# Order in which the sparse experts of an eight-core MoE layer are computed: by falling load, or from both ends of the load order in turn

## The chip, the cores and the metric

One Trainium2 chip, one program on its 8 cores, one launch. Each core computes half of the tokens of one of four sequences (2048 tokens of its own) and talks to no other core. The metric is the device time in microseconds of the slowest core.

## The reference

One encoder layer on x of 4 x 4096 x 1024, depth 1: two kinds of attention, an output projection, then a mixture of experts, and a last norm. The part that matters here, cut:

```python
def _hier_moe(h, ...):
    g_w, g_idx = lax.top_k(softmax(h @ wg_r + bg_r), 1)      # 1 of 4 groups
    top_v, top_i = lax.top_k(logits_of_that_group, 2)         # 2 of its 4 experts
    weights = g_w * softmax(top_v)
    y = 0
    for e in range(16):
        a = silu(h @ w_gate[e]) * (h @ w_up[e])                # 1024 -> 512
        y = y + combine[:, e:e+1] * (a @ w_down[e])            # 512 -> 1024
    return y
x = x + y;  out = rmsnorm(x)
```

So each token goes to two experts, and each core has 4096 pairs of token and expert to compute.

## The kernel before, in words

**Stages.** Projections and norm, differential attention, forgetting attention, output projection with routing, sparse experts, combination with the last norm. While the attention runs, GpSimd copies the experts' weights as bf16 into three DRAM scratches (`wg_scratch`, `wu_scratch`, `wd_scratch`). Only the expert stage and the tables ahead of it are touched here.

**Rank and room.** Each core counts how many of its tokens go to each expert and orders the experts by that count: `order_experts` (from L1166) makes `rho`, an expert's rank (0 is the most loaded), and with it `byrho`, a 16 x 16 matrix that is 1 where the expert belongs to place r. It compares `rho` with the sixteen constants `iota16`, columns 338 to 353 of the table `rk` (L1812), so place r is rank r. From `byrho` come the rows of the weights of place r (`widx`), the tiles of each expert (`tile_of`, from FIRST and TILES), and the check that no count is over its room (`room_left`, from ROOM). If one is, the flag `ovf` sends all engines into a dense branch in which every expert computes every token.

The room of each place is fixed when the program is built: `ROOM` (L19), 512 rows for the first and 224 for the last, 5056 rows in all. `TILES` are its tiles of up to 128 rows (46 in all), `FIRST` and `ROW` the running sums. All loops of the stage are unrolled over r = 0 to 15 and use these lists, so the lists set the shape of every matmul.

**TensorE** (`sparse_pe`, from L1558). For place r: the remaining three of the four gate and up groups (`gate_up(r, ft)`, each twice 8 matmuls over ROOM[r] columns, in `pe_gate_up`), with the turns of the token tiles of place r+1 in between (`turns` gives one tile ahead of ft 1, one ahead of ft 2, all others ahead of ft 3); then group 0 of place r+1; then the down groups of place r, 8 matmuls of 512 columns for each tile, however few rows the tile has. A turn is 8 transposes of a token tile (L1566). The turned tile is copied by VectorE into `xgT` (L1523), which all groups of a place wait for.

**VectorE and ScalarE.** ScalarE does SiLU of the gate bank (L1359) and VectorE multiplies it with the up bank (L1364). The down results are evacuated in halves, VectorE one (L1544), ScalarE the other (L1503), into one of 8 result buffers (`NYB`); for tile t both wait until the scatter of tile t-8 has landed.

**GpSimd** (`sparse_pool`, from L1446) issues all transfers of the stage in program order on its one queue, each an indirect DMA: for place r the token tiles (`token_rows`, L950; each waits until the tile four before it is turned), the gate and up weights (`weights`, L943; waits until place r-2 has ended its gate and up groups), the results of place r-3 (L1459, into `ys_scratch`), and the down weights (waits for the down groups of place r-2). Gate, up and down weights have two buffers each, 1 MB a buffer. In the rows `s_wg`, `s_wgb`, `s_wu`, `s_wub` are the gate and up buffers, `s_wdb` the down buffers, `s_xg` the token tiles, `s_Otok` the result buffers.

**Combination.** After the last scatter has landed, GpSimd reads `ys_scratch` back, 1 MB for each of 16 token tiles (L1488), into the six weight buffers; VectorE adds the two weighted results to x (L1552) and scales the norm (L1405), ScalarE squares (L1395), and SyncE stores the output.

Of the kernel before, what the change touches and what calls it, by code (L numbers as in the profile page):

```python
# [15 lines left out]
LAM_INIT = 0.8 - 0.6 * 1.0  # L16
NEXP = 16
CAP = 512
ROOM = [512, 448, 448, 384, 384, 352, 320, 320, 288, 288, 288, 256, 256, 256, 224, 224]  # L19
TILES = [(n + 127) // 128 for n in ROOM]  # L20
FIRST = [sum(TILES[:r]) for r in range(NEXP + 1)]
NT = FIRST[NEXP]
ROW = [sum(ROOM[:r]) for r in range(NEXP + 1)]
NO_TILE = 999.0
# [22 lines left out]
def slot_tile(t):  # L47

    r = max(r for r in range(NEXP) if FIRST[r] <= t)
    j = t - FIRST[r]  # L50
    return r, j, min(128, ROOM[r] - 128 * j)

# [28 lines left out]
def build():  # L81
# [43 lines left out]
    with ExitStack() as es:  # L125
# [784 lines left out]
        with ExitStack() as pc:  # L910
# [398 lines left out]
            with ExitStack() as c2:  # L1309
# [45 lines left out]
                def act_silu(e, s, gq, n):  # L1355
                    e.wait_ge(s["gated"], 2 * gq + 1)
                    if gq >= 2:
                        e.wait_ge(s["acted"], gq - 1)
                    e.activation(out=sg[gq % 2][:, 0:n], in_=banks[0 if gq % 2 == 0 else 2][:, 0:n], func=AF.Silu).then_inc(s["silued"], 1)  # L1359
# [56 lines left out]
                def act_shares(e):  # L1416
                    e.wait_ge(diff_ok, 2)
                    e.activation(out=gd[:], in_=gd[:], func=AF.Exp).then_inc(rt_exp, 1)
                    e.activation(out=dd[:], in_=dd[:], func=AF.Exp).then_inc(rt_exp, 1)
# [70 lines left out]
                def sparse_act(e):  # L1490
                    act_shares(e)
                    act_silu(e, sp, 0, ROOM[0])
                    for r in range(NEXP):
                        for ft in range(1, 4):
                            act_silu(e, sp, r * 4 + ft, ROOM[r])
                        if r + 1 < NEXP:
                            act_silu(e, sp, r * 4 + 4, ROOM[r + 1])
                        for t in range(FIRST[r], FIRST[r + 1]):
# [296 lines left out]
def _ranking():  # L1795

    p = np.arange(128)
    rk = np.zeros((128, 356), np.float32)
    rk[:, 0] = p
    rk[:, 1] = np.where(p < 64, 1.0, 256.0)  # L1800
    rk[:, 2:18] = np.arange(16)
    tile = np.full((128, 16, 16), 0.0, np.float32)
    for q in range(128):
        ex, j = q % 64 // 4, q % 4
        for r in range(16):
            tile[q, r, ex] = FIRST[r] + j if j < TILES[r] else NO_TILE
    rk[:, 18:274] = tile.reshape(128, 256)
    rk[:, 274:290] = ROOM
    rk[:, 290:306] = ROW[:16]
    rk[:, 306:322] = 128 * np.arange(16)  # L1810
    rk[:, 322:338] = 15 - np.arange(16)
    rk[:, 338:354] = np.arange(16)  # L1812
    rk[:, 354] = 2 * p + 1
    rk[:, 355] = 2 * p + 2
    return rk


def prep(inputs):
# [8 lines left out]
    def by_partition(w):  # L1827
# [11 lines left out]
        "identf": np.eye(128, dtype=f32),  # L1839
        "iota": np.ascontiguousarray(np.broadcast_to(np.arange(128, dtype=f32)[None, :], (128, 128))).astype(ml_dtypes.bfloat16),  # L1840
        "rk": _ranking(),
        "tri": np.triu(np.ones((128, 128), f32)),
        "onesf": np.ones((128, 128), f32),
# [44 lines left out]
```

## Time and profile before

| what | value |
|---|---|
| device time, three runs | 1479.06, 1479.69 (median), 1489.47 us |
| profiled execution, slowest core (5): its span, the only figure for its own time | 1495.8 us |
| spans of the eight cores in it | 1453.8 to 1495.8 us |
| TensorE busy on core 5 | 1198.2 us, 80% |
| VectorE, ScalarE, GpSimd busy | 48%, 52%, 23% |
| DMA on core 5 | 198.82 MB |
| expert stage on core 0, first full gate group to last down group | 1113.9 to 1368.5 us |

All times are from the start of each core's own span. A line of a timeline gives the start, the length, the engine, the line of the kernel, what it writes and reads, the shape and the count; in brackets the idle time of the engine before it and what ended it. Matmuls are pipelined, so the length of a group holds its last one's drain, and the distance between two starts is what a group costs. The profile's page is of core 5; other cores were asked by name.

### The profile page before, as it was taken

What the parts mean: (1) busy time and instruction counts of PE and PEld (TensorE: products, weight loads), DVE (VectorE), ACT (ScalarE), POOL (GpSimd) and SP (SyncE); (2) the same over time, 40 slices, a digit from 0 to 9 for tenths busy, and PEclk for the clock granted to TensorE, in tenths of its full rate; (3) what the DMA queues carried; (4) which work ended last, traced back from release to release, by engine and by line L of the source; (5) the groups of instructions that cost most, each with busy time, mean ns of one, the idle gap of its engine ahead of it and who ended that gap; (6) DMA issues with size and microseconds to landing.
All of it is one profiled execution on the core that took longest, in us unless ns stands there. A gap on an engine that the chain in (4) does not pass through costs nothing. (4 is left out here: it accounts for less than half of the span.)

```text
span 1495.8 us, 32003 instructions; the slowest of 8 cores (1453.8 to 1495.8 us)
## 1 busy us (share of the span) xinstructions
PE 1198.2 (80%) x11394; PEld 703.4 (47%) x11394; DVE 720.3 (48%) x1601; ACT 785.2 (52%) x1068; POOL 350.0 (23%) x440
## 2 busy tenths in 40 slices
PE   0799998999999979997878778699939999898500
PEld 0344444666656634443444444366634555565300
DVE  1576662556555651115564746345653333232288
ACT  1244445999989912227999999754302112121132
POOL 0233332111111101111111111111114445455210
PEclk9999998999999979997999999899958999999855
DMA  9543312787777724555767676643226688899597
GB/s 172 124 119 106 101 58 36 87 94 80 93 80 92 87 36 64 66 70 77 94 84 88 84 91 82 108 136 106 79 74 215 214 241 285 251 301 291 216 312 323
DMA packets 72686, 198.82 MB, mean 133 GB/s; under 512 B 12494, under 2 KB 19662, under 8 KB 64336
## 3 DMA queue, kind: packets, MB, share of 16 engines
q0 software_dynamic: 54784, 151.04, 51.6%
q1 hardware_dynamic: 17744, 45.67, 9.8%
q8 instruction: 99, 1.62, 0.5%
q14 instruction: 59, 0.48, 0.1%
HBM read 228.41 MB, written 84.41 MB: 209 GB/s over the span
## 5 line engine op out<-in xcount | busy, mean ns | idle before, releaser
L211 PE MATMUL pair<-s_QT,s_KT 64*128 64x256 bf16 (+1 forms) x2304 | 232.6, 278 | 52.2 <-ACT s_PTf L192 42.5
L192 ACT ACTIVATE s_PT<-pair 128x1024 bf16<-128x1024 f32 (+1 forms) x288 | 262.4, 1029 | 12.2 <-PE pair L211 11.6
L192 ACT ACTIVATE s_PTf<-pair 128x1024 bf16<-128x1024 f32 (+1 forms) x288 | 263.0, 1036 | 10.2 <-PE pair L211 9.0
L661 PE MATMUL bank<-s_V,s_PT 128*128 128x129 bf16 x2240 | 180.3, 224 | 9.2 <-DVE s_PT L202 5.3
L661 PEld LDWEIGHTS bank<-s_V,s_PT 128*128 128x128 bf16 x2240 | 130.0, 99 | 69.6 <-issue 68.7
L211 PEld LDWEIGHTS pair<-s_QT,s_KT 64*128 64x128 bf16 x2304 | 80.1, 94 | 115.4 <-issue 85.0
L897 PE MATMUL bank<-s_Vp,s_PTf 128*128 128x65 bf16 x2240 | 124.5, 199 | 10.9 <-DVE s_PTf L202 9.4
L897 PEld LDWEIGHTS bank<-s_Vp,s_PTf 128*128 128x128 bf16 x2240 | 89.2, 100 | 74.9 <-issue 74.6
L157 PE MATMUL bank<-s_Otok,s_hT 128*128 128x512 bf16 x512 | 122.7, 384 | 0.0
L1359 ACT ACTIVATE s_sg<-pair 128x288 f32<-128x288 f32 (+7 forms) x64 | 27.9, 443 | 125.4 <-PE pair L157 105.5
L850 DVE TENSOR_TENSOR s_Vp<-s_V,s_eb 128x780 bf16<-128x780 bf16 (+7 forms) x32 | 87.4, 2731 | 10.9 <-PEq L699 5.8
L157 PE MATMUL bank<-s_wdb,s_aT 128*128 128x512 bf16 (+3 forms) x368 | 85.3, 382 | 8.9 <-DVE s_Otok L1544 7.0
L202 DVE TENSOR_TENSOR s_PTf<-s_PTf,s_maskf 128x768 bf16<-128x768 bf16 x64 | 39.2, 623 | 100.2 <-ACT s_PTf L192 96.5
L1364 DVE TENSOR_TENSOR s_aT<-s_sg,pair 128x288 bf16<-128x288 f32 (+7 forms) x64 | 31.6, 495 | 107.1 <-PE pair L157 63.2
L168 POOL DMA_DIRECT2D wg_scratch<-wg x64 | 33.1, 517 | 207.8 <-ACT s_PT L192 95.3
L168 POOL DMA_DIRECT2D wu_scratch<-wu x64 | 33.2, 519 | 202.6 <-ACT s_PTf L192 87.6
L157 PEld LDWEIGHTS bank<-s_Otok,s_hT 128*128 128x128 bf16 x512 | 50.9, 99 | 62.1 <-issue 3.3
L168 POOL DMA_DIRECT2D wd_scratch<-wd x64 | 33.2, 519 | 192.7 <-ACT s_PTf L192 78.2
L202 DVE TENSOR_TENSOR s_PT<-s_PT,s_eb 128x768 bf16<-128x768 bf16 x64 | 39.2, 625 | 80.3 <-ACT s_PT L192 77.8
L759 DVE CAST s_KT<-pair 128x512 bf16<-128x512 f32 x32 | 21.8, 691 | 108.4 <-PE pair L157 108.4
L1503 ACT ACTIVATE s_Otok<-bank 128x512 f32<-128x512 f32 (+3 forms) x46 | 27.2, 595 | 89.2 <-PE bank L157 75.3
L718 ACT ACTIVATE s_V<-bank 128x512 bf16<-128x512 f32 x32 | 19.2, 600 | 100.0 <-PE bank L157 100.0
(217 smaller groups left out, 1925.7 us busy)
## 6 DMA issues: line engine op xcount, KB each, us to landing
s_Otok<-xb SPq DMA_DIRECT2D x32, 512.0 KB, 4.4
wg_scratch<-wg POOLq DMA_DIRECT2D x64, 256.0 KB, 5.6
wu_scratch<-wu POOLq DMA_DIRECT2D x64, 256.0 KB, 5.3
wd_scratch<-wd POOLq DMA_DIRECT2D x64, 256.0 KB, 5.6
s_xc<-xb SPq DMA_DIRECT2D x16, 512.0 KB, 3.7
out<-s_xgT SPq DMA_DIRECT2D x16, 512.0 KB, 9.4
hm_scratch<-s_hmb SPq DMA_DIRECT2D x16, 256.0 KB, 2.0
s_wdb<-ys_scratch POOLq DMA_DIRECT2D x4, 1024.0 KB, 23.1
```

Source lines behind the costliest of these rows:

```text
L157: last = e.matmul(out=out_ap, lhsT=l, rhs=r, start=(k == 0), stop=(k == n - 1))
L168: e.dma_start(out=dst[ex * 128:(ex + 1) * 128, cols], in_=w[ex][:, cols]).then_inc(turned16[ex], 16)
L192: e.activation(out=PT[:, g % RING, :].rearrange("p (z n) -> p z n", z=2)[:, :, 0:n], in_=pairs[g % 2][:, :].rearrange("p (z n) -> p z n", ...
L202: e.tensor_tensor(out=v, in0=v, in1=mk.unsqueeze(1).broadcast_to([128, 2, n]), op=ALU.min).then_inc(s["masked"], 1)
L211: mm = e.matmul(out=banks[2 * (g % 2) + z][:, k * 256:(k + 1) * 256 - q0], lhsT=KT[64 * z:64 * z + 64, st["d"], kb * 128:(kb + 1) * 128], ...
L661: mm = e.matmul(out=banks[4 + 2 * (u % 2) + z][:, q * 129:(q + 1) * 129], lhsT=PT[:, g % RING, at0:at0 + 128], rhs=V[:, st["kb"] + k, st[" ...
L759: e.tensor_copy(out=KT[:, d, blk * 512:(blk + 1) * 512], in_=banks[k % 4]).then_inc(k_kept, 1)
L850: e.tensor_tensor(out=Vp[u % 2][:, 0:nk, :].rearrange("p n (z w) -> p n z w", z=2), in0=V[:, 0:nk, d, :].rearrange("p n (z w) -> p n z w", ...
L897: mm = e.matmul(out=banks[4 + u % 4][:, o0:o0 + 65], lhsT=PT[:, g % RING, at0:at0 + 128], rhs=Vp[u % 2][:, st["kb"] + k, z * 65:(z + 1) * 65],
L1359: e.activation(out=sg[gq % 2][:, 0:n], in_=banks[0 if gq % 2 == 0 else 2][:, 0:n], func=AF.Silu).then_inc(s["silued"], 1)
L1364: e.tensor_tensor(out=aT[b2][:, ft, 0:n], in0=sg[gq % 2][:, 0:n], in1=banks[1 if gq % 2 == 0 else 3][:, 0:n], op=ALU.mult).then_inc(s["act ...
L1503: e.activation(out=ysb[t % NYB][0:m, 512:1024], in_=banks[4 + (2 * t + 1) % 3][0:m, :], func=AF.Copy).then_inc(sp["y_a"], 1)
```

## The change

The experts take their places from both ends of the order of load in turn. Place 0 has rank 0, place 1 rank 15, place 2 rank 1, place 3 rank 14, and so on to place 15, rank 7. Rooms and the table that matches ranks to places are permuted by the same list:

```diff
-ROOM = [512, 448, 448, 384, 384, 352, 320, 320, 288, 288, 288, 256, 256, 256, 224, 224]
+BY_LOAD = [512, 448, 448, 384, 384, 352, 320, 320, 288, 288, 288, 256, 256, 256, 224, 224]
+TURN = [k // 2 if k % 2 == 0 else 15 - k // 2 for k in range(16)]
+ROOM = [BY_LOAD[k] for k in TURN]
 TILES = [(n + 127) // 128 for n in ROOM]
 FIRST = [sum(TILES[:r]) for r in range(NEXP + 1)]
 NT = FIRST[NEXP]
...
     rk[:, 322:338] = 15 - np.arange(16)
-    rk[:, 338:354] = np.arange(16)
+    rk[:, 338:354] = TURN
```

ROOM becomes 512, 224, 448, 224, 448, 256, 384, 256, 384, 256, 352, 288, 320, 288, 320, 288.

## Rows read from the trace of the kernel before

**Rows 1.** Span and granted clock of cores 0 and 5

```profile
core 0: 1453.8 us, clock 0.925
...
core 5: 1495.8 us, clock 0.919
```

**Rows 2.** The page's forty slices of core 5, the DMA line

```profile
DMA  9543312787777724555767676643226688899597
```

**Rows 3.** Windows of core 0: length, engines' busy time, clock, DMA share, GB/s

```profile
1116.00:1370.00 254.00, 242.56 (x1724) 151.67 (x1722) 89.08 (x157) 57.05 (x111) 127.42 (x129) 1.00 0.83 278
1142.00:1164.00 22.00, 20.97 (x130) 10.95 (x127) 7.58 (x13) 4.56 (x8) 10.02 (x10) 1.00 0.52 178
1184.00:1201.00 17.00, 17.00 (x113) 9.86 (x112) 6.15 (x11) 3.75 (x7) 9.11 (x10) 1.00 0.77 276
1249.00:1264.00 15.00, 15.00 (x112) 9.61 (x112) 5.39 (x11) 3.50 (x7) 8.89 (x9) 1.00 0.97 307
1307.00:1319.00 12.00, 11.82 (x99) 8.71 (x98) 4.78 (x9) 2.78 (x7) 6.98 (x8) 1.00 0.96 333
1319.00:1334.00 15.00, 11.83 (x100) 8.75 (x101) 4.45 (x8) 3.26 (x7) 9.19 (x10) 1.00 0.97 302
```

**Rows 4.** Core 0, TensorE's waits for DMAs in 1125:1406: total us, times, longest

```profile
PE bank L1566 <- DMA s_xg<-hm_scratch,s_ids: 3.9, 3, 1.9
PE pair L157 <- DMA s_wub<-wu_scratch,s_widx: 2.2, 2, 1.2
...
PE pair L157 <- DMA s_wu<-wu_scratch,s_widx: 0.8, 1, 0.8
```

**Rows 5.** The same waits, of core 2

```profile
PE bank L1566 <- DMA s_xg<-hm_scratch,s_ids: 5.4, 4, 2.6
PE pair L157 <- DMA s_wub<-wu_scratch,s_widx: 4.0, 2, 2.4
...
PE pair L157 <- DMA s_wu<-wu_scratch,s_widx: 1.3, 2, 1.0
```

**Rows 6.** Core 0, TensorE's timeline: two groups behind gaps

```profile
1326.47 1.03 PE L157 MATMUL pair<-s_xgT,s_wgb 128*128 128x256 bf16 x8 [1.22 <-DMA s_wub<-wu_scratch,s_widx]
...
1333.79 0.61 PE L1566 MATMUL bank<-s_identb,s_xg 128*128 128x128 bf16 x8 [1.95 <-DMA s_xg<-hm_scratch,s_ids]
```

**Rows 7.** Core 0, DMA view of 1300:1356, then (last line) 1184:1264; us to landing

```profile
DMA packets 3727, 17.93 MB, mean 320 GB/s; under 512 B 930, under 2 KB 930, under 8 KB 2152
...
s_xg<-hm_scratch,s_ids POOLq DMA_INDIRECT x6, 11.6
...
s_wub<-wu_scratch,s_widx POOLq DMA_INDIRECT x2, 11.3
...
s_xg<-hm_scratch,s_ids POOLq DMA_INDIRECT x15, 9.3
```

**Rows 8.** Core 0, GpSimd's timeline: issue of weights and of a token tile

```profile
1314.34 0.99 POOL L943 DMA_INDIRECT s_wgb<-wg_scratch,s_widx  x1 [2.52 <-PE pair L157]
...
1322.06 1.02 POOL L950 DMA_INDIRECT s_xg<-hm_scratch,s_ids  x1 [0.31 <-issue]
```

**Rows 9.** Core 0, TensorE's timeline: groups of 384 and 256 columns, down groups

```profile
1184.79 1.47 PE L157 MATMUL pair<-s_xgT,s_wgb 128*128 128x384 bf16 x8
1186.09 1.46 PE L157 MATMUL pair<-s_xgT,s_wub 128*128 128x384 bf16 x8
...
1307.73 1.04 PE L157 MATMUL pair<-s_xgT,s_wgb 128*128 128x256 bf16 x8
1308.61 1.04 PE L157 MATMUL pair<-s_xgT,s_wub 128*128 128x256 bf16 x8
...
1315.16 3.62 PE L157 MATMUL bank<-s_wdb,s_aT 128*128 128x512 bf16 x16
```

**Rows 10.** Core 5, timelines of VectorE, then TensorE, behind a late scatter

```profile
1218.59 0.69 DVE L1544 COPY s_Otok<-bank 128x512 f32<-128x512 f32 x1 [4.25 <-remote]
...
1219.42 1.87 PE L157 MATMUL bank<-s_wdb,s_aT 128*128 128x512 bf16 x4 [2.50 <-DVE s_Otok L1544]
```

## The prediction

> **What bounds the kernel now.** I read the spans of all cores first [rows 1]: 1453.8 us on the shortest core, 1495.8 us on the slowest, which is the one on the page. The profiled execution's own time is known only as that span; it stands 16.1 us over the median of the three runs (1479.69 us) and 6.3 us over the highest, so I work out a difference and take it off the median. Next I read the forty slices [rows 2]: the change acts only in the expert stage, from slice 30 on, and there the DMA digits are 8 and 9. On core 5 some DVE and ACT records are missing and its gaps are often named "issue", so for the stage I go to core 0, where each gap has a named cause.
>
> Cut by expert on core 0 [rows 3], TensorE is 95 to 100% busy while the experts are large: 17.00 of 17.00 us with the DMA engines at 0.77 and 276 GB/s at 384 rows, and the second expert (448) draws only 178 GB/s at 0.52. At the end it turns round: in 1307:1319 (256 rows) the DMA share is 0.96 at 333 GB/s, and in 1319:1334 TensorE is busy 11.83 of 15.00 us with the DMA share 0.97 at 302 GB/s. So TensorE bounds the stage up to the last five experts, and the transfers bound the last five. The reason is in the program: every expert needs 3 MB of weights whatever its load, and the weight buffers are two deep, so the idle bandwidth of the early experts can't be used for the late ones. What it costs is the waits for DMAs after the stage has started: 3.9 + 2.2 + 0.8 = 6.9 us on core 0 [rows 4]; on core 2 5.4 + 4.0 + 1.3 = 10.7 us [rows 5]. No other wait of TensorE there is for a DMA.
>
> **What the change does, part by part.** The constants ROOM, TILES, FIRST, ROW and the table that matches rank to place change together: the number of tiles (46), of rows (5056), of instructions on each engine and of bytes is the same. So the busy time of TensorE in the stage stays, and the cost of the edit itself is nothing: ROOM is unrolled when the program is built, and the table has its old size. What moves is which expert is beside which. The tiles by place are 4,2,4,2,4,2,3,2,3,2,3 and then 3 five times; before they were 4,4,4, eight times 3, and five times 2.
>
> *Removed: the waits of the last five.* I take two chains. Let E be the end of an expert's gate and up groups and D the end of its down groups. The rows give the pieces [rows 9]: eight matmuls of 384 columns take 1.30 us (1184.79 to 1186.09), eight of 256 take 0.88 (1307.73 to 1308.61), and 16 down matmuls, two tiles, 3.62 us, or about 1.75 us a tile; a turn of a tile is about 0.45.
> Weights: they are issued after E of the expert two before, and are needed one E later. Between two 256s that is 4 x 1.76 + 3.5 + 2 x 0.45 = 11.4 us. GpSimd issued the gate weights at 1314.34 and TensorE got on at 1326.47 after 1.22 us of waiting [rows 6, 8]; the down groups began at 1315.16, 1.76 us after E, so E was 1313.4 and the up weights land about 13.0 us after E, though their own issue to landing is 11.3 us [rows 7]. 13.0 against 11.4 is a stall of 1.6 us, near the 1.22 seen.
> Tokens: they are issued behind D. At 1322.06 [rows 8] the next tile was asked for, 3.3 us after D (1315.16 + 3.62 = 1318.8), since GpSimd was still issuing the results of a three-tile expert; the tile was turned at 1333.79 after 1.95 us of waiting [rows 6]. Issue to landing is 11.6 us there and 9.3 us in the middle of the stage [rows 7].
> In the new order the tightest neighbours are a 256 behind a 384. Weights: 4 x 1.76 + 3 x 1.73 + 3 x 0.45 = 13.6 us against 13.0: they land in time, by 0.6 us. With a 384 in the middle it is 4 x 2.6 + 3.5 + 0.9 = 14.8 us, and after a four-tile expert more. Tokens: D to D is 3 x 1.76 + 1.35 + 2.6 + 3.5 = 12.7 us; the queue of GpSimd holds two weight issues and two results (5.2 us) against 6.9 us to D, so it is no longer late and asks for the first tile at about D + 1.5. It lands at D + 10.8 to D + 13.1, so 1.9 us early to 0.4 us late. So the 6.9 us go, and what is late next are these token tiles, in three places (7, 9 and 11).
>
> *Added: a nearly full DMA load from the start.* A 384 moved 17 us x 276 GB/s = 4.7 MB and a 256 moved 12 x 333 = 4.0 MB [rows 3], to which I add up to 0.4 MB for what is shifted over the cuts; the pair is 8.7 to 9.1 MB in 16.9 + 11.5 = 28.4 us of TensorE, 306 to 320 GB/s. In the last stretch core 0 had a mean of 320 GB/s with the engines nearly always busy [rows 7]: it fits, with nothing to spare. The trace doesn't show such a pair, so I bound it. Lower end: no new wait, 0 us. Upper end: the lowest rate at full share, 302 GB/s [rows 3], at which a pair takes 28.8 to 30.1 us, up to 1.7 us over, in five pairs (places 6 to 15) 8.5 us. I take 1.0 us, nearer the lower end, because in 1249:1264 core 0 took 307 GB/s, just such a demand, with TensorE busy 15.00 of 15.00 us [rows 3], and because a shortfall has first to use up the slack of the chains above.
>
> The Trainium skill has a figure for the same limit: HBM Reference, section Specifications (TRN2), gives about 358 GB/s for each core when both of a pair stream. By it the pair would need 9.1 / 358 = 25.4 us of 28.4, no new wait would be left, and the estimate would be 1479.7 - 6.9 = 1472.8 us. The trace is lower than that figure over a stretch (320 GB/s at nearly full share), and I go by the trace.
>
> *Order on the queues.* SyncE issues nothing in the stage. On GpSimd every wait keeps its form: a token tile waits for the turn of the tile four before it, weights for E two before, results for nothing that is late. In front of a four-tile expert stands a two-tile one, so two of its tiles wait for turns that come 1 to 3 us into the expert before; they are used 12 us later. The result buffers are eight deep. On core 5 an evacuation waited 4.25 us and TensorE 2.50 us behind it [rows 10], where two four-tile experts in a row fill all eight buffers with one three-tile expert behind them. After the change no two neighbours have over six tiles, so a tile's buffer was mostly freed one expert earlier; no such wait remains. That is 0 on core 0 and up to 3 us on core 5; I count 0 and keep 3 for the low end. The short wait for the copy of the third tile, ahead of each four-tile expert, is there twice before and twice after (places 2 and 4).
>
> *The two ends.* The first expert is the same. The last has 288 rows in place of 224, and its last tile has 32 rows, not 96: the gate product in front of the last down groups is a little longer, the last scatter a little smaller but behind a full one. I bound the two together at 1 us either way and take 0. The combination behind it has the same bytes and starts as much earlier as the stage ends.
>
> **Sum.** -6.9 + 1.0 + 0 + 0 = -5.9 us on core 0. The slowest core is not core 0; on core 2 the removed term is 10.7 us, so -5.9 is not the most that can be had. Predicted: 1479.7 - 5.9 = 1473.8 us, 0.4% less; by the profiled span 1489.9.
>
> **Rivals.**
> A: the gaps are only shared out anew. The stage has the DMA engines at 0.83 over its whole length [rows 3], the small experts with 0.6 us of slack are just at the edge, and the combination is all DMA. For it: the tight sums above. Against it: gapless TensorE at 307 GB/s. Price: 6.9 of new waits, 1479.7 us.
> B: slower. The place is the pairs from place 6 on; with all eight cores asking for some 300 GB/s all through, the rate falls to the 302 GB/s of rows 3. Then 8.5 us of waits for weights stand against 6.9 removed, and with the token tiles late by 0.4 us in three places it is +2.8: 1482.5 us. It decides once the rate under full load is below some 305 GB/s. For it: that very row. Against it: the neighbours of that row, 333 before it.
> C: larger gain. Core 5's whole span is 42 us over core 0's [rows 1], and some 20 us of it I find in this stage. If that comes from late results and tokens and the smoother load ends it, 10.7 + 3 and as much as 15 to 20 us go: 1462 us. Against it: the missing records point to a disturbance by other things than the order.
> D: the change doesn't do what it says. If place and room didn't match, the overflow flag would send the kernel to the dense branch: 16 x 4 x 96 matmuls of 512 columns at 3.62/16 us, 1390 us in place of some 255. Rank and room are permuted by the same list, so I give it nothing.
>
> The Trainium skill, DMA: Bandwidth & Descriptors, section on latency, speaks against the change: HBM access takes 0.2 us on average and 2 us at high load. By that rule landings would come up to 1.8 us later through the whole stage, which is rival B's side. The trace has the loaded case in its 11.6 us against 9.3 [rows 7], and I use that.
>
> **How the numbers follow.** Forecast (2 to 11 us less): 0.60. A (within 2 us): 0.20. B: 0.12. C: 0.08. A measurement of this kernel tells about 1%, 14.8 us, from no change. Only C reaches it below (0.07); of B a tail of 0.05 could lie above it. So faster 0.07, same 0.88, slower 0.05. The range goes from 1479.7 - 13.7 = 1466.0, all of core 2's waits and core 5's result wait gone, to 1479.7 + 4.3 = 1484.0, B and a little over it for the spread of the runs (1479.06 to 1489.47).
>
> **What would show it.** Right: on core 0 the waits of TensorE for token and weight DMAs fall from 6.9 to 1 us or so; what is left stands at places 7, 9 and 11 for tokens; the DMA share is 0.8 to 0.95 in every expert, no longer 0.52 in the second; the gaps behind the last five are gone; the evacuation wait of core 5 is gone; TensorE's busy time is unchanged; the combination takes as long as before. Wrong: new waits for up weights before places 8, 10 and 12 (rate too low, B); a DMA share at 1.0 through the middle; a combination that got longer by what the stage lost (A).

## The result and the profile after

Beside the kernel before, the changed kernel came out slower, at 1.018 (95% interval 1.0113 to 1.0247, from two executions of it): 1501.9 and 1521.4 us against 1479.1, 1479.7 and 1489.5. Two later visits, both to one chip, gave 1.0044 (0.9988 to 1.0099), which includes no difference, and, without an interval, 1478.8, 1499.1 and 1500.3 us beside 1478.2 and 1488.1. It was never faster; the forecast was 1473.8 us with a range up to 1484.0. (A program on eight cores runs some per cent longer in some executions, with a lower clock on one die; such executions are left out of the times and ratios below, and profiles taken in one are not used for late time.)

The spans of the profiled execution, 1501.86 us long, come first, as they did in [rows 1]:

```profile
core 0: 1457.3 us, clock 0.930
core 1: 1482.4 us, clock 0.923
core 2: 1497.8 us, clock 0.922
core 3: 1500.3 us, clock 0.919
core 4: 1456.4 us, clock 0.930
core 5: 1463.0 us, clock 0.920
core 6: 1463.6 us, clock 0.922
core 7: 1443.8 us, clock 0.932
```

Core 7 is 10.0 us shorter than the shortest core before; core 3 is 4.5 us longer than the longest before. That suggests one effect that helps and another one that hurts, not on the same cores. Bytes (198.82 MB) are as before.

**Where the gain is.** The windows of core 7, the stage, then a stretch of place 1, then a later one, answer to [rows 3]; under them its waits of TensorE in 1116:1360, which answer to [rows 4, 5]:

```profile
1116.00:1355.00 239.00, 234.98 (x1691) 149.07 (x1689) 87.20 (x150) 53.51 (x107) 123.33 (x124) 1.00 0.86 291
1132.00:1144.00 12.00, 11.06 (x104) 8.47 (x103) 5.05 (x9) 2.67 (x6) 3.69 (x4) 1.00 0.69 248
1184.00:1201.00 17.00, 17.00 (x106) 9.40 (x105) 5.83 (x10) 3.92 (x8) 7.23 (x9) 1.00 0.87 316
```

```profile
PE bank L1568 <- DVE s_xgT L1525: 1.9, 2, 0.9
PE bank L159 <- DVE s_aT L1366: 1.1, 1, 1.1
PE bank L1568 <- DMA s_xg<-hm_scratch,s_ids: 0.7, 1, 0.7
PE pair L159 <- DMA s_wu<-wu_scratch,s_widx: 0.4, 1, 0.4
```

TensorE is busy for 234.98 of 239 us, the transfers run at 291 GB/s on average, and the waits for transfers are 0.7 + 0.4 = 1.1 us, where core 0 had 6.9 before. That is what the prediction wanted. Core 7 is the best of its die: the same waits are 4.2, 3.2 and 3.3 us on cores 4, 5 and 6. So the four cores have 3.0 us on average, and cores 0 to 3 before had 6.9, 6.3, 10.7 and 5.1, on average 7.3.

**Where the loss is.** On core 3 (TensorE, 1116:1410; then VectorE and ScalarE, 1116:1400) another kind of row leads:

```profile
PE bank L1568 <- DVE s_xgT L1525: 12.7, 10, 4.3
PE bank L1568 <- DMA s_xg<-hm_scratch,s_ids: 8.6, 2, 8.0
PE bank L159 <- DVE s_Otok L1546: 7.0, 5, 3.0
PE pair L159 <- DVE s_xgT L1525: 6.3, 5, 1.7
```

```profile
DVE s_xgT L1525 <- remote: 13.7, 5, 7.0
...
DVE s_Otok L1546 <- remote: 8.2, 4, 3.8
```

```profile
ACT s_Otok L1505 <- remote: 18.8, 5, 6.1
ACT s_sg L1361 <- remote: 9.3, 1, 9.3
...
ACT L1361 <- remote: 6.7, 1, 6.7
```

The wait for token DMAs stands at 1118.94 and 1121.46, ahead of the first expert; from 1125 on core 3 has none. "Remote" means that the profile found no instruction ending near the release. Every one of these waits is for a semaphore that TensorE gives: tile turned, gate or up group done, down group done. One of them in core 3's timeline:

```profile
1167.06 0.61 PE L1568 MATMUL bank<-s_identb,s_xg 128*128 128x128 bf16 x8
...
1167.51 1.68 PE L159 MATMUL pair<-s_xgT,s_wg 128*128 128x448 bf16 x8
1167.88 0.98 POOL L1461 DMA_INDIRECT ys_scratch<-s_Otok,s_yid  x1 [0.27 <-issue]
...
1169.02 1.68 PE L159 MATMUL pair<-s_xgT,s_wu 128*128 128x448 bf16 x8
1169.13 1.04 POOL L945 DMA_INDIRECT s_wdb<-wd_scratch,s_widx  x1 [0.27 <-issue]
1170.44 1.03 POOL L952 DMA_INDIRECT s_xg<-hm_scratch,s_ids  x1 [0.27 <-issue]
1171.73 1.01 POOL L952 DMA_INDIRECT s_xg<-hm_scratch,s_ids  x1 [0.27 <-issue]
1174.17 0.69 DVE L1525 COPY s_xgT<-bank 128x1024 bf16<-128x1024 bf16 x1 [7.01 <-remote]
1174.82 1.00 POOL L952 DMA_INDIRECT s_xg<-hm_scratch,s_ids  x1 [2.08 <-remote]
...
1175.00 0.80 PE L1568 MATMUL bank<-s_identb,s_xg 96*128 96x96 bf16 x8 [4.31 <-DVE s_xgT L1525]
...
1175.60 2.98 PE L159 MATMUL pair<-s_xgT,s_wg 128*128 128x448 bf16 x8
...
1177.20 0.55 ACT L1361 ACTIVATE s_sg<-pair 128x448 f32<-128x448 f32 x1 [9.29 <-remote]
```

The turn ended at 1167.67, yet VectorE copies at 1174.17 and GpSimd goes on at 1174.82: the semaphore came 6.5 us late. TensorE went on meanwhile (1167.51, 1169.02) and then stood for 4.31 us behind the copy; behind the gap the same eight matmuls take 2.98 us in place of 1.68. The granted clock there is 0.53, so mostly the lower level (1.2 in place of 2.4 GHz); ahead of the gap it was 1.00:

```profile
1167.50:1170.70 3.20, 3.20 (x20) 1.48 (x16) 0.00 (x0) 0.41 (x1) 2.39 (x4) 1.00 0.98 320
1175.60:1178.40 2.80, 2.80 (x11) 1.18 (x9) 0.48 (x1) 0.55 (x1) 0.62 (x2) 0.53 0.88 313
```

I call this a late hand-over, and **late time** the stretch from the end of the matmul to the arrival of its semaphore, where it is over 1 us, its receiver stood idle for 0.6 us and the profile names no releaser but "remote", overlaps merged. In the profile after it is 18.3, 23.3, 33.1 and 30.4 us on cores 0 to 3 and nothing on cores 4 to 7. Before, it was 16.2, 19.8, 6.2 and 15.8 us on cores 4 to 7 and nothing on cores 0 to 3. So it was there already, on one die only, and [rows 10] was one of them: VectorE's evacuation at 1218.59 stood in a "remote" wait of 4.25 us for a down group, not for a scatter.

This count is a low one: where a later matmul happens to end as the semaphore arrives, the profile names that matmul. Matching every receiver to its own matmul by their order in the program (46 turns, 128 gate and up groups, 92 down groups) gives 47.1 us a core on the affected die before and 68.2 after, and again nothing on the other die. The time is lost in the expert stage: from its first gate group to its last down group the affected die needed 267.9 us on average before and 277.4 after, the other one 255.6 and 249.7.

The spans of each core in every execution say the same (medians of 11 executions before and 8 after, on one chip where cores 0 to 3 were the affected ones):

| cores | before | new order | mean difference |
|---|---|---|---|
| 4, 5, 6, 7 | 1465.7, 1452.7, 1462.2, 1454.0 | 1460.2, 1443.9, 1458.5, 1449.8 | -5.5 us |
| 0, 1, 2, 3 | 1465.5, 1477.6, 1463.4, 1474.6 | 1466.0, 1486.2, 1474.2, 1477.0 | +5.6 us |

By means in place of medians it is -3.5 and +8.1 us, so the loss is the surer of the two. The slowest core is on the affected die in 51 of 53 executions before and in 11 of 13 of the new order, so the metric sees the loss. Which die is affected goes with the chip: it was cores 0 to 3 on three chips (e1 to e9, e14 to e17) and cores 4 to 7 on two (e10 to e13, e18), in every profile taken there.

### The profile page after: what moved, and what is told of

It is laid out like the page before. It is cut to its first block and busy times, and to the rows that moved or that the text cites. A ratio compares the mean times of both kernels' runs of the same rounds, so it can differ in the third digit from the quotient of the medians.

```text
span 1500.3 us, 32003 instructions; the slowest of 8 cores (1443.8 to 1500.3 us)
## 1 busy us (share of the span) xinstructions
PE 1200.1 (80%) x11394; PEld 703.4 (47%) x11394; DVE 720.9 (48%) x1601; ACT 785.6 (52%) x1068; POOL 349.6 (23%) x440
## 2 busy tenths in 40 slices
DMA packets 72686, 198.82 MB, mean 133 GB/s; under 512 B 12491, under 2 KB 19659, under 8 KB 64336
## 5 line engine op out<-in xcount | busy, mean ns | idle before, releaser
L1361 ACT ACTIVATE s_sg<-pair 128x256 f32<-128x256 f32 (+7 forms) x64 | 27.8, 443 | 126.7 <-PE pair L159 105.5
L852 DVE TENSOR_TENSOR s_Vp<-s_V,s_eb 128x780 bf16<-128x780 bf16 (+7 forms) x32 | 87.4, 2732 | 10.7 <-PEq L701 5.5
L1366 DVE TENSOR_TENSOR s_aT<-s_sg,pair 128x256 bf16<-128x256 f32 (+7 forms) x64 | 31.6, 495 | 108.6 <-PE pair L159 69.8
L170 POOL DMA_DIRECT2D wg_scratch<-wg x64 | 33.1, 517 | 203.6 <-ACT s_PT L194 90.2
L761 DVE CAST s_KT<-pair 128x512 bf16<-128x512 f32 x32 | 21.9, 691 | 107.4 <-PE pair L159 107.4
```

The lines of the kernel that those rows point to most:

```text
L170: e.dma_start(out=dst[ex * 128:(ex + 1) * 128, cols], in_=w[ex][:, cols]).then_inc(turned16[ex], 16)
L761: e.tensor_copy(out=KT[:, d, blk * 512:(blk + 1) * 512], in_=banks[k % 4]).then_inc(k_kept, 1)
L852: e.tensor_tensor(out=Vp[u % 2][:, 0:nk, :].rearrange("p n (z w) -> p n z w", z=2), in0=V[:, 0:nk, d, :].rearrange("p n (z w) -> p n z w", ...
L1366: e.tensor_tensor(out=aT[b2][:, ft, 0:n], in0=sg[gq % 2][:, 0:n], in1=banks[1 if gq % 2 == 0 else 3][:, 0:n], op=ALU.mult).then_inc(s["act ...
```

## The experiments

"Gap" is the mean difference between the slower and the quicker die (means of four cores) over the executions; late time is the mean of the affected die's four cores in one profile. The last column is the same by the matching in program order. The 14.5 us before are from a profile in which cores 4 to 7 were affected, the 26.3 us after from one with cores 0 to 3, so perhaps from different chips. In e4 to e6 part of the weights stays unloaded, and in e8 to e11 rows are not chosen by the routing, so these kernels don't compute the layer's result.

| kernel | issues in indirect form | ratio to before (interval), or times | gap, us | late time, us | matched, us |
|---|---|---|---|---|---|
| before (53 executions) | 140 | 1 | 9 | 14.5 | 47.1 |
| new order | 140 | 1.018 (1.0113 to 1.0247) | 34.6 | 26.3 | 68.2 |
| new order: e1 | 140 | 1.0044 (0.9988 to 1.0099) | 20.3 | | |
| new order: e17 | 140 | 1478.8, 1499.1, 1500.3 | 20.0 | 28.5 | 62.9 |
| e2 mixed from place 5 | 140 | 1.0028 (0.9967 to 1.0089) | 7.3 | 16.1 | 48.5 |
| e3 rising | 140 | 1.0163 (1.0004 to 1.0322) | 15.2 | 23.4 | 58.1 |
| e7 mixed up to place 7 | 140 | 1485.3, 1493.0 | 25.2 | 20.2 | 56.2 |
| e4 half of up, down rows | 140 | 1.0114 (1.0023 to 1.0205) | 35.8 | 32.5 | 86.4 |
| e5 an eighth of the weights, new order | 140 | 1.0037 (0.9975 to 1.0099) | 21.9 | 17.3 | 50.9 |
| e6 the same, order before | 140 | 1476.2, 1478.9 | 14.0 | 19.1 | 51.4 |
| e8 plain loads, new order | 46 | 0.9904 (0.9869 to 0.9940) | 3.5 | 2.1 | 5.0 |
| e9 plain loads, order before | 46 | 0.9941 (0.9917 to 0.9965) | 3.5 | 0 | 0.2 |
| e10 plain weights, new order | 92 | 0.9903 (0.9870 to 0.9937) | 5.6 | 3.5 | 10.3 |
| e11 plain tokens, new order | 94 | 0.9930 (0.9899 to 0.9961) | 5.8 | 11.2 | 20.5 |
| e12 joint, new order | 124 | 0.9953 (0.9924 to 0.9982) | 5.7 | 11.2 | 35.7 |
| e13 joint, order before | 124 | 1.0003 (0.9958 to 1.0048) | 9.0 | 4.9 | 24.3 |
| e14 pauses, new order | 140 | 1473.9, 1475.4, 1481.2, 1494.9 | 12.3 | | |
| e15 pauses, order before | 140 | 1475.5, 1476.4, 1487.3 | 4.6 | 10.5 | 30.6 |
| e16 joint, pauses, new order | 124 | 1464.8, 1464.8, 1467.3 | 2.0 | | |
| e18 the same | 124 | 0.9938 (0.9870 to 1.0006) | 3.5 | 2.2 | 11.8 |

**e1: the change again.** No edit.

> The changed kernel once more, on another visit to the chip. Load theory (L): on one group of cores, semaphores that TensorE gives in the expert stage reach VectorE, ScalarE and GpSimd 1.5 to 8 us after the matmul has ended, wherever the DMA engines are near full share, and the new order makes that so through the whole stage: again 1.01 to 1.025 times the time before, the slowest core with a stage 20 to 40 us longer than the shortest core's, and the shortest core at 1443 to 1445 us. Noise theory (N): the lateness has nothing to do with the order, and the ratio comes out at 0.99 to 1.005 this time. Order theory (O): as L.

The ratio of 1.0044 lies in N's range and under that of L and O. What speaks against noise alone is the cores, which split as in the table of medians above: noise would not shorten one die and lengthen the other.

**e2, e3, e7: other orders.**

```diff
-TURN = [k // 2 if k % 2 == 0 else 15 - k // 2 for k in range(16)]
+TURN = [0, 1, 2, 3, 4, 15, 5, 14, 6, 13, 7, 12, 8, 11, 9, 10]    # e2
+TURN = [0] + list(range(15, 0, -1))                              # e3
+TURN = [0, 15, 1, 14, 2, 13, 3, 12, 4, 5, 6, 7, 8, 9, 10, 11]    # e7
```

> Ranks 0 to 4 stay together in front, and only the other eleven are taken from both ends (0 1 2 3 4 15 5 14 6 13 7 12 8 11 9 10). No short expert stands beside one of 448 or 512 rows. DMA share is low for the first four places and near full for the other twelve. L: late semaphores only from place 5 on, so between the two kernels: ratio to the kernel before 1.00 to 1.015. O (what hurts is a short expert beside a four-tile one): 0.995 to 1.00, no more late semaphores than before. N: 1.00 plus or minus 0.005. On the shortest cores all theories expect the waits for weights and tokens at the end of the stage to be gone (6.9 us on core 0 before).

> The largest expert first, then by rising load: 512, 224, 224, 256 and so on up to 448, 448. The DMA engines are near full in the first half of the stage and at about half at its end. No pair of short and four-tile expert but the first. L: late semaphores in the first half of the stage only, about as many as the kernel before has at its end: ratio 0.995 to 1.01. O: no more late semaphores than before, ratio 0.995 to 1.00. The waits of TensorE for transfers (6.9 us on core 0 before) move to places 1 to 5 and stay at 5 to 10 us under both.

> Both ends in turn only for the first eight places, the rest by falling load (0 15 1 14 2 13 3 12 4 5 6 7 8 9 10 11). The run that mixed only from the sixth place on came out at 1.003, the one with the small experts in front at 1.016. If it is the small experts in the first half of the stage that cost the time, this one is at 1.004 to 1.015, like the full change or worse; if the cost grows with the number of places with a full load, it is between, 1.000 to 1.005. Cores 4 to 7 are expected 3 to 7 us shorter than before under both.

With small experts in the front half the gap and the late time grow (e3: 15.2 and 23.4 us, e7: 25.2 and 20.2), and with mixing at the end alone they hardly do (e2). On the metric only e3's loss stands clear of noise, above every range expected of it; the two times of e7 lie among those of the kernel before on its chip (1472.9 to 1493.7), and e2's 1.0028 fits all three theories. e3 has one short expert beside a large one and is among the slowest, so adjacency (O as first put) is not it.

**e4, e5, e6: the load taken off.** From the third place on, `n` is 64 for up and down in e4, and 16 for all three in e5 and e6.

```diff
-                                     in_offset=bass.IndirectOffsetOnAxis(ap=widx[:, r:r + 1], axis=0),
+                                     in_offset=bass.IndirectOffsetOnAxis(ap=widx[0:n, r:r + 1], axis=0),
```

> The order of the changed kernel, but from the third place on only 64 of the 128 rows of the up weights and of the down weights are loaded (the rest of the buffer keeps older weights), so 1 MB of some 4.4 MB per expert is left out and the DMA share should fall to about 0.7. Every instruction and every wait stays. L: the late semaphores go or fall to a third, and the ratio to the kernel before is 0.985 to 0.995. O: they stay, since the order is the same: ratio 1.01 to 1.02. N: neither, 0.99 to 1.005 by what the chip does on that day.

> The order of the changed kernel; from the third place on only 16 of the 128 rows of the gate, up and down weights are loaded (the rest keeps older weights), so the stage moves some 1.5 MB per expert in place of 4.4. Instructions, waits and issues stay. What the runs so far show: the late semaphores of TensorE lie in stretches where the DMA engines are busy 0.9 to 1.0. L (they are held up by the transfers): late time on the cores 0 to 3 falls from 15 to 45 us a core to under 5, and the slowest core ends near the clean ones, ratio 0.97 to 0.985. O (they come with the order of short and long experts whatever is moved): late time stays over 15 us a core and the ratio at 1.00 to 1.02.

> The order of the kernel before, with the weights cut down in the same way (16 of 128 rows from the third place on). L: no late semaphores, no waits for transfers, so the order no longer matters: within 0.3% of the same cut in the new order, ratio 0.97 to 0.985. O: it beats the same cut in the new order by 0.5 to 1.5%.

This took down my first theory (L) as it stood, which rested on late hand-overs lying in stretches with a DMA share of 0.9 or more where the stage has 0.8. In e5 core 1 has, over the whole stage,

```profile
1116.00:1370.00 254.00, 233.25 (x1642) 144.78 (x1643) 85.44 (x153) 52.55 (x103) 124.64 (x129) 0.96 0.38 128
```

a share of 0.38 at 128 GB/s, and VectorE's and ScalarE's waits there still read

```profile
DVE s_xgT L1525 <- remote: 7.8, 2, 6.2
```

```profile
ACT s_sg L1361 <- remote: 8.3, 1, 8.3
```

e4 even had more late time with less load; no theory here explains that one. Nor does O as first put explain e5 and e6: with little load the two orders have the same late time (17.3 and 19.1 us) and, on cores 0 to 3 of their profiles, a stage of the same length (265.4 and 266.0 us), though e5 is 0.7% slower than e6 by the medians of their times (six and two). e5 and e6 also give a control: with no transfer to wait for, the unaffected cores 4 to 7 have medians with a mean of 1453.9 us in the new order and 1454.1 in the old one. So what the new order wins there goes with the waits for transfers; in the profiles above they fell from 7.3 to 3.0 us, which is 4.3 of the 5.5.

What held in all kernels up to e7 was another thing: in the 1.5 us before a late hand-over GpSimd is at work on an indirect issue 0.70 to 0.78 of the time, against a mean of 0.42 to 0.49. Hence theory P.

**e8, e9: plain transfers from the same queue.**

```diff
-                e.indirect_dma_start(out=out[:]..., in_=w_d[:, :], in_offset=...(ap=widx[:, r:r + 1], axis=0), ...)
+                e.dma_start(out=out[:]..., in_=w_d[128 * r:128 * (r + 1), :])
...
-                e.indirect_dma_start(out=xg[t % 4][0:m, :], ..., in_=hm_d[:, :], in_offset=...(ap=ids[0:m, t:t + 1], axis=0), ...)
+                e.dma_start(out=xg[t % 4][0:m, :], in_=hm_d[128 * (t % 16):128 * (t % 16) + m, :])
```

> The order of the changed kernel, but GpSimd asks for tokens and weights with plain transfers of the same size (tile t takes rows 128 (t mod 16) of the token scratch, place r the weights of expert r, so neither is gathered by routing); only the result scatters are still indirect. Bytes, waits and queue stay. So far: in all kernels, with full or a third of the load, late TensorE semaphores begin where GpSimd is 0.70 to 0.78 busy issuing indirect transfers, against a mean of 0.42 to 0.49. Theory P (the issuing of indirect transfers holds TensorE's semaphores up, on one die): with 94 of 140 indirect issues gone late time falls from 15 to 45 us a core to under 10, and the slowest core is at 0.975 to 0.99 of the kernel before. Theory L (transfers hold them up): the load is the same, so nothing changes: 1.00 to 1.015. O (order itself): also 1.00 to 1.015.

> The same plain transfers in the order of the kernel before. P: late time under 10 us a core here too, ratio 0.98 to 0.995, and the new order now beats this one on the slowest core by about what it beats it on the undisturbed cores, 3 to 9 us. L and O: 0.995 to 1.005, and the new order 5 to 15 us slower than this one.

P was right in sign and in both orders, and in size but for e8's ratio, which is just above the 0.975 to 0.99. The load is full, as core 1 of e8 shows over the stage:

```profile
1116.00:1370.00 254.00, 240.98 (x1710) 150.89 (x1711) 89.87 (x159) 55.89 (x109) 91.41 (x134) 0.97 0.91 296
```

0.91 and 296 GB/s, and fifteen of the sixteen cores of the two profiles have no late time at all (the other one 8.3 us). The stage is now as long on one die as on the other: 251.1 and 250.1 us in e8, 258.1 and 258.5 in e9. And the new order is the faster one on the metric too: 1471.8 us against 1478.0 in the medians, 0.9904 against 0.9941; the means differ by 5.8 us, give or take some 4 us. The groups of GpSimd on core 1 show what a plain issue costs it:

```profile
L1457 POOL DMA_INDIRECT ys_scratch<-s_Otok,s_yid x43 | 42.4, 985 | 21.3 <-issue 10.8 <-ACT s_Otok L1501 10.5
L950 POOL DMA_DIRECT2D s_xg<-hm_scratch x45 | 24.6, 552 | 23.8 <-PE bank L1564 22.6 <-issue 1.2
```

0.55 us in place of about 1.0. The profile counts both forms on the same queue, q0, software_dynamic. The Trainium skill, DMA: Bandwidth & Descriptors, section SWDGE vs HWDGE vs iDMA, has GpSimd compute the descriptors of plain and indirect transfers alike; the trace agrees on the queue, so the difference probably lies in how GpSimd makes them, which no run here shows. Nor do they tell the indirect form from the time that GpSimd spends on it, as a plain issue is also shorter.

**e10 to e13: which issues, and how many.** e10 and e11 each take one half of the edit of e8. In e12 and e13 gate and up weights lie side by side in one scratch and one buffer (the edit is cut to the issue itself; TensorE then waits on the one semaphore):

```diff
-                        weight_rows(e, wgb_d, r, wgb[b2], sp["wg_in"][b2])
-                        weight_rows(e, wub_d, r, wub[b2], sp["wu_in"][b2])
+                        weight_rows(e, wgu_d, r, wgu[b2], sp["wg_in"][b2])
```

> New order; only the weights are asked for with plain transfers (place r takes expert r), tokens and results stay indirect: 48 of 140 indirect issues gone. If every indirect issue holds TensorE's semaphores up alike, late time falls by a third and the ratio is 0.995 to 1.00; if it is the large weight transfers in indirect form, late time falls under 10 us a core and the ratio is 0.988 to 0.993, as with both plain.

> New order; only the tokens are asked for with plain transfers (fixed rows), weights and results stay indirect: 46 of 140 indirect issues gone, 18 per cent of the bytes. If every indirect issue counts alike, as the run with plain weights, 0.995 to 1.00. If the weights in indirect form are the cause, late time stays at 15 us a core or more and the ratio is 1.00 to 1.01.

> New order; gate and up weights lie side by side in one scratch and one buffer, so one indirect transfer of 2 MB takes the place of two of 1 MB: 16 indirect issues fewer, same bytes, same result. If the number of issues counts, late time falls by about a tenth and the ratio is 0.998 to 1.005 (a tenth to a fifth under the new order as it stands); if the bytes in indirect form count, nothing changes: 1.003 to 1.01.

> The same joint gate and up weights in the order of the kernel before. Number of issues counts: 0.996 to 1.00, and better than the new order with joint weights by 2 to 8 us. Bytes count: 1.00 plus or minus 0.003.

Fewer indirect issues, fewer late hand-overs: both kinds count, the weights more (3.5 us left, against 11.2 with plain tokens; neither expectation had this mixture). e12 moves the same bytes with 16 issues fewer and turns the new order from a loss into 0.9953. That is a larger gain than its range, and late time fell by about half or more, not by a tenth: 16 weight issues fewer left as much of it as 46 token issues fewer did (11.2 us; matched 35.7 against 20.5), so the bare number isn't the measure either. In the old order late time falls too (e13), but gap and ratio stay as they were, so I had the two the wrong way round, and late time alone doesn't set the metric.

**e14 to e18: pauses.** The same 140 issues, but no more than four back to back; the fill takes 0.54 us.

```diff
+                    def breathe():
+                        asked[0] += 1
+                        if asked[0] % 4 == 0:
+                            e.memset(idle[:], 0.0).then_inc(idled, 1)
+                            e.wait_ge(idled, asked[0] // 4)
```

> New order, nothing taken out: after every fourth indirect issue of the stage GpSimd fills a 2 KB-per-row tile of its own with zeros and waits for it, a pause of about half a microsecond to one and a half. The trace of the new order on undisturbed cores shows seven trains of 9 to 12 indirect issues back to back, that of the old order two to four of 8 to 12, and late semaphores begin 4 to 10 us into a train. Train theory: with the trains cut to four, late time falls under 10 us a core and the ratio is 0.993 to 1.00, below the unpaused new order. If only the number of issues counts, late time stays at that of the new order and the pauses cost a little: 1.00 to 1.015.

> The same pauses in the order of the kernel before, which has fewer long trains. Train theory: late time under 10 us a core, ratio 0.994 to 1.00, and the new order with pauses beats it by 2 to 8 us. Number alone: 1.00 to 1.005, and it beats the new order with pauses.

> New order, joint gate and up weights and the pauses. Joint weights alone came out at 0.995. Train theory: late time near nothing, ratio 0.989 to 0.995. Number alone: as joint weights alone, or slower by the pauses, 0.995 to 1.00.

> The changed kernel unaltered, beside the three with pauses on the same chip. It came out at 1.018 and 1.004 before. Every theory left expects 1.00 to 1.02, with cores of the undisturbed die 3 to 8 us shorter and those of the other one 3 to 10 us longer than in the kernel before.

> Joint weights and pauses in the new order once more, for an interval: three undisturbed times of 1464.8, 1464.8 and 1467.3 stood beside 1478.2 and 1488.1 of the kernel before. If fewer and shorter trains of indirect issues are what the new order needed, the ratio to the kernel before is 0.986 to 0.993, late time under 12 us on each core, and both dies are within 10 us of each other; if those three were luck, it is 0.993 to 1.00, as with joint weights alone.

With pauses alone the result stays open: the four times of e14 overlap those of e17 and don't beat those of e15, and e15 has 10.5 us of late time with no more than four issues back to back, so a long train isn't needed for one. Joint weights with pauses has the lowest times of the kernels that compute the layer's result: seven of nine in two visits lie between 1462.9 and 1467.3 us, two at 1480.2 and 1480.4. Late time and gap of e18 are as the train theory had them, its ratio of 0.9938 is just in the other range, and the interval reaches 1; that it beats joint weights alone (0.9953) isn't shown. The spans of e18 are even:

```profile
die 0 (median of its cores): 1455.4 us, clock 0.922
die 1 (median of its cores): 1454.3 us, clock 0.926
```

## Why the prediction was wrong

*Removed: the waits of the last five.* Right in mechanism where nothing else acts, and a little too large: 6.9 us were to go with 1 us left, and the four unaffected cores have 3.0 us left on average (1.1 on core 7) of 7.3. On core 7 the wait for tokens stands at 1270.29, the turn for place 11, one of the three places named; the one for up weights at 1263.63, place 10, was not expected in the likeliest case. The unaffected cores became 5.5 us shorter by their medians (forecast 5.9), somewhat more than the waits explain; so near a hit is in part luck.

*A nearly full DMA load.* Right near its low end. Over 1116:1360 the unaffected cores move 287 to 295 GB/s with TensorE idle for 5.7 to 8.5 of 244 us. Rival B's 302 GB/s at full share is no limit by itself: core 7 has the same two figures without any idle time of TensorE.

```profile
1319.00:1334.00 15.00, 15.00 (x114) 9.52 (x113) 5.63 (x11) 3.48 (x7) 10.95 (x11) 1.00 0.97 302
```

The second expert's share rose from 0.52 to 0.69, not to 0.8.

*Order on the queues.* **This step failed.** It put the new order's effect on the hand-overs between engines at 0, kept 3 us for the low end and nothing for the high one. It read core 5's evacuation wait as a late scatter. It was a late semaphore of TensorE, which two neighbours with fewer tiles don't shorten. What the runs showed in its place: while GpSimd issues indirect transfers, TensorE's semaphores reach the other engines late on one die; in the new order there is more of it, 26.3 and 28.5 us a core against 14.5 (matched in program order 68.2 and 62.9 against 47.1), and the stage on the affected die is 277.4 and 269.3 us long against 267.9. The increase of 12 to 14 us by the low count is of the size by which the gap between the dies grew on one chip (9 to 20 us); the first visit had 34.6.

*The sum.* It was made on core 0, which was on the unaffected die, while the metric is taken on the other. There the removed term hardly exists: in 1125:1406 the profile gives none of core 5's waits to a DMA (6.7 us of them have no cause named, as "issue"), and cores 4, 6 and 7 have 1.7, 4.3 and 2.3 us. The first rows of core 5's waits of TensorE in the kernel before are

```profile
PE bank L157 <- DVE s_Otok L1544: 7.0, 6, 2.5
PE pair L157 <- DVE s_xgT L1523: 6.0, 4, 2.4
PE bank L1566 <- issue: 4.5, 3, 4.1
```

The text saw 42 us between cores 0 and 5 and held missing records to point to "other things than the order". Missing records go with the affected die and not with late hand-overs: of TensorE's 266 semaphore updates in the stage core 3 after has 252 on record and core 7 all, but core 0 of e9, with no late hand-over, has only 251. What would have shown it is that each hand-over named "remote" can be followed to the engine that gives the semaphore.

*The rivals.* B ended on the right side by the wrong mechanism, and its 1482.5 us is under what was measured. C looked at the right place, core 5's late results and tokens, with the sign turned round. The forecast of less than 1% either way fits e1, not the first visit.

*Two ends.* Right. The time from the last down group to the end is 85.4 us on core 7, and was 85.3 on core 0 before, so rival A's longer combination didn't come.

**Open.** Why the new order has more late hand-overs with the same number of issues. On unaffected cores GpSimd issues more long trains in it (on core 4 seven of 9 to 12 issues, on core 0 before two), but e14 and e15 don't settle it, and with little load the late time doesn't differ (e5, e6), so the load may have a part in it after all. Late time is from one profile of each kernel. Why only one die is affected, and which path the semaphore shares with GpSimd's work, no run here tells. Weights gathered by routing with plain transfers were not tried; e8 to e11 take fixed rows.

## What to carry to other kernels

- Make the sum on the core that sets the metric. Where cores differ by more than the effect at stake, first find what separates them: here a change worth -5.5 us on four cores was worth +5.6 us on the others (medians).
- A "remote" wait is a question, not a name for noise: find whose semaphore it is, and set its arrival against the end of the instruction that gives it.
- A correlation with a busy resource (DMA share 0.9 or more in the late stretches) is cheap to test by taking the load away at the same number of issues. Here the late hand-overs stayed without the load and went with the indirect issues: one transfer of 2 MB in place of two of 1 MB cut them in both orders and made the new order faster than the kernel before (0.9953), though not the old one (1.0003).

## What the runs showed of the hardware that was not expected

- A semaphore of TensorE can arrive 1 to 10 us after its matmul has ended, while TensorE itself goes on: 6.5 us in the timeline above. In these traces it is only those of TensorE, only in the expert stage, and only on one die, the same one for all kernels on a chip; e9's four cores have a single one, of 1.0 us.
- It goes with GpSimd's work on indirect transfers (94 of 140 issues made plain: 26 to 2 us a core, or 68 to 5 matched in program order), not with the bytes alone (0.38 DMA share: still 17 to 19 us, or 51).
- Behind the gap of 4.31 us TensorE's granted clock was 0.53 in place of 1.00, so such a gap can cost more than its length: 2.98 us in place of 1.68 for the next eight matmuls of 448 columns.
